# A two-layer fp32 block: order of the split-weight products in the projections

### What is the reference?

```python
def first_block(x, w_in, ...):                  # forgetting attention + short conv + pooling
    proj = einsum('bsd,de->bse', x, w_in[l])
    ...
    x = layer_norm(ALPHA * x + einsum('bse,ed->bsd', y, w_out[l]), ...)

def second_block(x, w_in, ...):                 # sparse attention + SSD mixer
    u = einsum('bsd,de->bse', h, w_in[layer])
    q, k, v, z_attn, q_idx, k_idx, w_idx, z_ssd, xbc, dt_raw = _split_cols(u, IN_WIDTHS_2)
    ...                                         # indexer, for each block of queries:
    logits = relu(einsum('bqhd,bsd->bqhs', q_idx, k_idx))     # 16 heads of width 64
    score = einsum('bqhs,bqh->bqs', logits, w_idx)            # top-k of it selects the keys
    ...
    h = layer_norm(ALPHA_2 * h + einsum('bse,ed->bsd', mixed, w_out[layer]), ...)
```

### Which lines change?

Inside a unit the 24 products are ordered anew: first both products with the high weights, for all eight planes, behind a wait for the rounded unit; then the eight products with the low weights, behind the wait for the low part. The calls of `after` stand in the second loop. The wait for `planes_ready` inside `project` goes; no caller passes `planes_cut`. Number and operands of the products are the same.

```diff
                 for u in range(2):
                     s = 2 * p + u
+                    pe.wait_ge(hi_ready, 4 * m + s - 3)
+                    for k in range(UK):
+                        e, hi = u * UK + k, w_hi[:, s, P * k:P * k + P]
+                        mm(ACC[p][:, :], hi, planes_hi[:, e, :], e == 0, False)
+                        mm(ACC[p][:, :], hi, planes_lo[:, e, :], False, False)
                     pe.wait_ge(lo_ready, 4 * m + s - 3)
                     for k in range(UK):
-                        e = u * UK + k
-                        if planes_cut is not None:
-                            pe.wait_ge(planes_ready, planes_cut(e))
-                        hi, lo = w_hi[:, s, P * k:P * k + P], w_lo[:, s, P * k:P * k + P]
-                        mm(ACC[p][:, :], hi, planes_hi[:, e, :], e == 0, False)
-                        mm(ACC[p][:, :], hi, planes_lo[:, e, :], False, False)
+                        e, lo = u * UK + k, w_lo[:, s, P * k:P * k + P]
                         last = mm(ACC[p][:, :], lo, planes_hi[:, e, :], False, e == KT - 1)
                         if k == UK - 1:
                             last.then_inc(unit_used, 1)
                         if e in after:
                             after[e]()
```

### Where does the old version spend its time?

One profiled execution on the slowest core, in us unless ns is written; L12 is line 12 of the kernel. 1 busy time (PEld: TensorE's weight loads), 2 busy tenths in 40 slices (PEclk: granted clock), 3 DMA queues, 4 the chain that ended last, 5 costly groups with the idle time before them and its releaser, 6 DMA issues.

```text
span 1710.5 us, 21921 instructions
## 1 busy us (share of the span) xinstructions
PE 1697.0 (99%) x7998; PEld 1394.2 (82%) x7998; DVE 760.0 (44%) x1268; ACT 632.7 (37%) x884; POOL 700.2 (41%) x300
## 2 busy tenths in 40 slices
PE   9999999999999999999999999999999999999997
PEld 6888888888888888888888888888668888888886
DVE  6323321222111134211662745648789854566226
ACT  6434433444222224212552333334452544462120
POOL 4433343333444444445244434334236333326451
PEclk9999999999999999999999999999999999999999
DMA  6323223322333332533253442434223222227332
GB/s 237 112 91 93 93 86 93 96 90 89 102 97 92 95 97 86 172 123 99 65 208 111 135 128 95 130 104 124 62 75 98 87 74 74 86 62 271 123 98 99
DMA packets 56223, 186.16 MB, mean 109 GB/s; under 512 B 5928, under 2 KB 6184, under 8 KB 55376
## 3 DMA queue, kind: packets, MB, share of 16 engines
q1 hardware_dynamic: 46512, 160.19, 30.4%
q10 hardware_dynamic: 9632, 24.88, 4.2%
HBM read 176.57 MB, written 8.47 MB: 108 GB/s over the span
## 4 chain that ended last, share of the span: by engine, by line
PE 98%; DVE 1%; ACT 0%; DMA 0%; issue 0%; SPq 0%; DVEq 0%; ACTq 0%
PE bank L472 96%; PE bank L476 2%; DVE feats L1350 0%; DMA feats<-in_x_t 0%; DVE planes_lo L1562 0%; DVE bank L1555 0%; ACT w_hi L899 0%; ACT bank L1139 0%; DVE stats L1513 0%; ACT feats L1121 0%; DVE planes_lo L1361 0%; ACT planes_hi L945 0%; ACT planes_hi L1145 0%; DVE mv L1542 0%; SPq L346 0%
## 5 line engine op out<-in xcount | busy, mean ns | idle before, releaser
L425 POOL TENSOR_TENSOR w_lo<-raw,w_hi 128x1024 fp32r<-128x1024 f32 x272 | 667.3, 2455 | 969.6 <-ACT w_hi L899 969.6
L472 PE MATMUL bank<-planes_hi,w_hi 128*128 128x512 f32 (+1 forms) x1776 | 694.6, 391 | 1.7 <-ACT planes_hi L945 1.2
L472 PE MATMUL bank<-planes_hi,w_lo 128*128 128x512 f32 (+1 forms) x1776 | 685.3, 386 | 0.0
L472 PE MATMUL bank<-planes_lo,w_hi 128*128 128x512 f32 (+1 forms) x1776 | 684.7, 386 | 0.1
L899 ACT ACTIVATE w_hi<-raw 128x1024 fp32r<-128x1024 f32 x276 | 292.8, 1061 | 906.7 <-PE bank L472 866.7
L472 PEld LDWEIGHTS bank<-planes_hi,w_hi 128*128 128x128 f32 x1776 | 333.6, 188 | 84.5 <-issue 17.2
L472 PEld LDWEIGHTS bank<-planes_hi,w_lo 128*128 128x128 f32 x1776 | 333.6, 188 | 68.1
L472 PEld LDWEIGHTS bank<-planes_lo,w_hi 128*128 128x128 f32 x1776 | 333.8, 188 | 67.1 <-DVE planes_lo L1361 1.3
L472 PE MATMUL bank<-w_hi,planes_hi 128*128 128x512 f32 x480 | 187.6, 391 | 0.0
L472 PE MATMUL bank<-w_hi,planes_lo 128*128 128x512 f32 x480 | 186.8, 389 | 0.0
L472 PE MATMUL bank<-w_lo,planes_hi 128*128 128x512 f32 x480 | 186.8, 389 | 0.0
(11 more groups left out here) (293 smaller groups left out, 1404.8 us busy)
## 6 DMA issues: line engine op xcount, KB each, us to landing
raw<-in_stream SPq DMA_DIRECT2D x281, 512.0 KB, 3.6
h_rows<-feats ACTq DMA_DIRECT2D x4, 1024.0 KB, 9.1
feats<-in_x_t SPq DMA_DIRECT2D x7, 512.0 KB, 8.9
out<-feats ACTq DMA_DIRECT2D x7, 512.0 KB, 2.7
rope_q<-cum_dram ACTq DMA_DIRECT2D x8, 256.0 KB, 3.2
bias<-in_x_rows ACTq DMA_DIRECT2D x2, 1024.0 KB, 6.3
probs<-in_x_rows ACTq DMA_DIRECT2D x2, 1024.0 KB, 8.0
rope_q<-decay_dram SPq DMA_DIRECT2D x8, 256.0 KB, 5.6
```

The costliest lines, as they stand in the source:

```text
L425: nc.gpsimd.tensor_sub(w_lo[:, s, :], raw[:, s, :], w_hi[:, s, :].bitcast(fp32)).then_inc(lo_ready, 1)
L472: return nc.tensor.matmul(o, a, b, start=start, stop=stop)
```

### How fast was the old version?

| what | value |
|---|---|
| time, median of three executions | 1711.92 us |
| span of the profiled execution (its own time is not listed apart) | 1710.5 us |
| TensorE matmul busy (PE) | 1697.0 us, 99% |
| TensorE weight load busy (PEld, overlaps PE) | 1394.2 us, 82% |
| VectorE (DVE), ScalarE (ACT), GpSimd (POOL) busy | 760.0, 632.7, 700.2 us |
| share of PE in the chain that ended last | 98% |
| mean granted TensorE clock, of full speed | 0.998 |

### What did the forecast say?

TensorE, busy for 99% of the span, was taken to bound the kernel. Stands of 1.0 to 1.3 us for five pairs, 5 to 6 us in all, gave about 1717.5 us, 0.3% slower, between 1713 and 1723.

### Did it help?

Run time stayed within half a per cent, up by 0.2%.

The changed kernel takes 1715.51 us (median of 16 executions, 1715.26 to 1715.91), the kernel before 1712.14 us in the same session: 3.37 us more, a ratio of 1.002 with a 95% interval from 1.0012 to 1.0027. The profiled execution spans 1713.8 us in place of 1710.5; the granted clock is 0.998 in both.

A forecast was written before the change was run, and what follows sets the result against it.

The forecast's parts named there:

- within 0.2%: Whole kernel: the outcome that its time stays within 0.2% of the kernel before; chance 0.2.
- slower: Whole kernel: the outcome that the change makes it slower, with 1717.5 us expected; chance 0.75.
- Deferring the wait for the low part gains nothing: Start of a weight unit: low-weight products showed 0.0 us idle ahead; starting on the high part gains at most 1.7 us.
- The reordered products keep their pace: Products of all units: same in number and shape after reordering, so the same pace was expected.
- 1.0 to 1.3 us of stand for each of five pairs of heads, 5 to 6 us in all: Indexer's score parts: TensorE arrives before ScalarE's ReLUs end and stands, 1.0 to 1.3 us a pair, 5 to 6 in all.
- The estimate that had no row behind it: Ahead of a waiting score part: 0.15 us each for the signal and the weight load that no longer hides.
- VectorE's sums can add a little: Indexer's stage: ScalarE waits for VectorE's sums, which can add a little to the stands; no size given.
- The stalls shrink and the 1.7 us of waits for first products go: Strongest way to the other side: ReLU and signal just in time, stalls 0.3 us a pair, 1.7 us gone, giving 1711.7 us.

### Why was the prediction right, and where its sum was too high?

**The cause.** The kernel became 3.4 us slower because the new order moves the indexer's scores, which hang into the projections, closer together than ScalarE can empty their banks. A pair of heads has three score parts, of 256, 384 and 512 columns. The calls stand in the loop of the low-weight products, where two neighbouring planes are one product apart and not three; so a score part comes three (or two) products behind the one ahead and not nine (or six), and TensorE stands until both ReLUs of that part are done. With the order of before put back in the five tiles that carry scores, the kernel took 1712.22 us, level with 1712.11 before; with the new order in those five tiles alone it took 1715.59 us, the whole loss; with ScalarE's ReLUs, which empty the banks, cut to 32 columns and all else as in the change, 1711.92 us. TensorE has no slack to take such a stand up, so each comes out at the end: the trace after the change is level with the one before up to the indexer's stage and 3.3 us behind from its end on.

The 3.37 us are 0.2% of the time, on the border between the forecast's "within 0.2%" (chance 0.2) and "slower" (0.75). That the kernel became slower is clear of the noise (ratio 1.0012 to 1.0027); the forecast's 1717.5 us was 2 us too high.

**"Deferring the wait for the low part gains nothing."** Right. Nothing waited for it: GpSimd idles for 970 us, and the new order in every projection without scores left the time at 1712.22 against 1712.11 us. A wait that never ends last can be put off for free, and for nothing.

**"The reordered products keep their pace."** Right: up to the indexer's stage, after 1195 us of reordered products, the changed kernel is level with the one before (0.07 us ahead).

**"1.0 to 1.3 us of stand for each of five pairs of heads, 5 to 6 us in all."** The mechanism and the number of pairs were right; this term was mis-sized. A stand is the distance between the starts of two parts, less what TensorE needs for the way by itself. That is read where it waits for nothing: with the ReLUs cut to 32 columns, 1.52 us to a pair's second part, and 1.74 us to the third with three products between; with two products 1.51 us, from a later pair of the changed kernel, in which nothing waits for the part ahead. TensorE's timeline after the change has that pair's second and third part at

```profile
1265.89 0.92 PE L472 MATMUL bank<-vN,feats 64*128 64x384 f32 x4
1267.40 1.13 PE L472 MATMUL bank<-vN,feats 64*128 64x512 f32 x4
```

So the stand ahead of a pair's second part is 1.72 to 1.74 less 1.52, 0.2 us, where 0.45 was forecast. Ahead of the third it is 2.13 less 1.74, 0.39 us (0.55 forecast), in the two pairs that stand in the first of a tile's two weight units, and 2.13 less 1.51, 0.62 us (0.8 forecast), in the three of a second unit. That makes 0.6 and 0.8 us a pair and 3.7 us in all; the kernel lost 3.4, and where the other 0.3 us come back was not traced. Two readings made the forecast too high.

- TensorE's own time between parts was taken from the mean of a long stretch of split products, 0.76 us for three. Next to a score part the first product is followed only after 0.33 us in place of 0.23, and the way into the next part is as long. TensorE's timeline before the change shows it: the products behind the part at 1224.48 start at 1225.11 and then at

```profile
1225.44 0.39 PE L472 MATMUL bank<-planes_lo,w_hi 128*128 128x512 f32 x1
1225.67 0.40 PE L472 MATMUL bank<-planes_hi,w_lo 128*128 128x512 f32 x1
...
1227.06 0.40 PE L472 MATMUL bank<-planes_hi,w_lo 128*128 128x512 f32 x1
1227.39 0.92 PE L472 MATMUL bank<-vN,probs 64*128 64x384 f32 x4
```

  Three products took 0.89 us and two 0.66 (forecast: 0.51). TensorE arrives some 0.14 us later than thought, and stands that much less.
- The time from a 256-column part to the end of its ReLUs was read as 1.72 us from one pair of the trace before. There ScalarE was still rounding a weight unit when the scores came. Its timeline before the change shows the rounding, and the ReLU right behind it:

```profile
1224.31 1.06 ACT L899 ACTIVATE w_hi<-raw 128x1024 fp32r<-128x1024 f32 x1
1225.39 0.39 ACT L1257 ACTIVATE vT<-bank 128x256 f32<-128x256 f32 x1
```

  After the change ScalarE is free when the scores come, and the time is 1.58 us (1208.52 to 1210.10).

The estimate that had no row behind it, 0.15 us for the signal and the weight load that no longer hides, was right: 0.14 to 0.15 us lie between the end of a ReLU pair and the next part.

**"VectorE's sums can add a little."** They added nothing. After the change the first ReLU of every part of these five pairs starts on TensorE's signal, and with the ReLUs cut to 32 columns but the sums as long as before the loss was gone.

**"The stalls shrink and the 1.7 us of waits for first products go", the way to no loss.** The stalls did shrink, to 0.6 and 0.8 us a pair against the 0.3 of that case; of the 1.7 us only 0.4 went.

### What carries over to other kernels?

When a loop is reordered, look at what else hangs on its steps: calls that were spaced by the loop's work come as close as the new loop lets them, and if each waits for another engine's answer to the one before, the distance is part of the schedule. Read the time of such an answer from an instance in which the answering engine was free, and the asker's own pace from a stretch with the same neighbours, not from a long uniform one. And before a wait is put off, check that something ever waited there.

### What did the runs show of the hardware?

**Behind short gaps that repeat, the clock fell.** With score parts one product apart TensorE is listed as idle for 0.6 us and 0.77 us in each pair. By the distances, and as an estimate, it is about 0.67 and 0.85 us (1.74 and 2.13 us from part to part, where TensorE alone would need 1.07 and 1.28). In two of the five pairs, those in a tile's first unit, the granted clock then fell from 2.4 to 1.2 GHz: its mean was 0.74 and 0.83 in two stretches of 4 us, and 0.50 and 0.70 in two of 2 us, and part and products took some 1.6 us more each time (the first time a 512-column part took 1.95 us to the next product in place of 1.06). This is that part in TensorE's timeline, and the product behind it:

```profile
1203.82 2.02 PE L472 MATMUL bank<-vN,probs 64*128 64x512 f32 x4 [0.77 <-ACT bias L1257]
1205.77 0.79 PE L472 MATMUL bank<-planes_hi,w_hi 128*128 128x512 f32 x1
```

Executions of this kernel at 1720.5 and 1720.7 us had a mean clock of 0.997, those at 1722.0 to 1722.2 us of 0.996, which fits one fall and two. The other three pairs had the same gaps and no fall; what tells them apart was not tried, and that the gaps brought the fall on is argued from this one kernel, not shown. After the change itself, with stands of 0.2 to 0.62 us, the clock stayed at 1.00 in the stage. The Trainium skill ("TensorE: Matmul & The Clock Gate", "Why this matters for your kernels") says to leave no idle gaps above a length that it gives between bursts of products, or the clock falls back. The trace agrees that idle time comes ahead of the fall, but no single gap here was longer than about 0.85 us, which is short of that length: the clock fell with gaps that this rule lets pass, and the measurement decides.

**A listed matmul hides the first part of a wait.** The stand ahead of each second part, 0.2 us by the distances, is listed nowhere, and ahead of the third 0.30 to 0.55 us are listed where the distances give 0.39 to 0.62: 2.2 us listed in all, of 3.7. The Trainium skill ("Perfetto Trace Analysis", "Per-engine timelines") states that the profile's end of a TensorE instruction is an estimate from its size and the delay of SBUF, not an observation. The trace agrees: products of 512 columns are listed with 0.39 us and start 0.23 us apart. For TensorE, small waits are read from distances between starts.
